# Value projections of a hybrid decoder: both column halves in one pass, with their PSUM banks and copies regrouped

## The chip, the cores and the metric

The kernel runs on one core of one Trainium2 chip. The metric is device time in microseconds, the median of several executions. The engines are TensorE (PE; its weight loads are listed apart, as PEld), VectorE (DVE), ScalarE (ACT), GpSimd (POOL) and SyncE (SP, which issues most DMAs).

## The reference

One layer of a hybrid decoder: 512 prompt rows and 8 sample rows of width 1024 are normalised and multiplied by one wide input matrix. Its columns feed a Mamba-2 branch and a dilated window attention with three head groups of eight heads of 64. The part that matters here:

```python
hn = _rmsnorm(x, norm_w)
u = hn @ w_in
z_ssd, xbc, dt_raw, q, k, v, z_att, g_ssd, g_att = jnp.split(u, _split_points(), axis=-1)
...
q = _rope(_rmsnorm(q.reshape(b, t, ATT_HEADS, ATT_HEAD_DIM), q_norm_w), pos)
k = _rope(_rmsnorm(k.reshape(b, t, ATT_HEADS, ATT_HEAD_DIM), k_norm_w), pos)
v = v.reshape(b, t, ATT_HEADS, ATT_HEAD_DIM)
...
alpha = jax.nn.softmax(jnp.stack(lses, axis=-1), axis=-1)
o = jnp.einsum('bthdg,bthg->bthd', jnp.stack(outs, axis=-1).astype(F32), alpha)
o = o.reshape(b, t, D_ATT) * jax.nn.silu(z_att.astype(F32))
```

The values `v` are projected, kept in head order for the attention, and stored as cache. `alpha` merges the outputs of the three groups.

## The kernel before

**Products.** Activations and weights are split into a high and a low part in fp32r, and each product is three matmuls (high by high, high by low, low by high). The 520 rows (8 sample rows first, `B`, then 512 prompt rows, `T`) make two halves of `HALF` = 260 columns. `KD` = 8 tiles of 128 make the contraction.

**The hand-written order.** `plan()` writes one list of steps, `PLAN`, and each engine's program walks that list and does its own part of each step. Engines meet only at semaphores, so each runs ahead until it has to wait; within an engine the order is that of the list.

**The first phase** goes over six half head groups (x = 0 to 5), each with three weight items: q, k and v. A q or k item is five row tiles (`rows`, t = 0 to 4, 24 matmuls each, L701); tile 4 is the sample rows. A v item is four steps. Before, step `("vcols", i, unit, hf)` makes one unit (128 channels) for one half: 24 matmuls into one bank (L714). Behind each such step stands a slot of follow-up work for older tiles: exponentials of the attention (`exps`), the norm of the row tile before (`norm`), the square of the present one (`copy`), the transpose of an older one (`turn`, PE L737, copied by ACT at L1221 into qT or kT), then the v work, then score, transpose and value matmuls of the attention (L749, L761, L770, L775, L790, L794).

**The v work.** `vcopy` on ACT copies a finished half out of its bank into `vT` (for hf = 0 also the 8 sample columns). Every copy on ACT is listed at L1221, that of a weight cast too. From x = 2 the copy writes with a stride (dilated groups). `vturn` (PE L725, L728) transposes a unit one or two steps later, and `vrows` (DVE L1700, L1706) copies it to `vv` and `qS`. The cast of the next weights is an ACT cast to `wH` and a DVE subtraction to `wL` (L1603). The cast for item i + 1 waits for the end of item i - 1.

**Three banks in a ring.** `row_ring()` hands out banks 0, 1 and 2 in turn to row tiles, halves of v and v transposes. `Bank.take` makes PE wait until all earlier users of the bank have been freed. A row tile's bank is freed by DVE after its `qn` instruction (L1726, slot of the following tile), a v half by ACT after its copies, a v transpose by DVE. A v item takes six places of the ring before, in the order half (0,0), half (0,1), half (1,0), transpose 0, half (1,1), and after the next item's first row tile transpose 1.

**The merge.** After the phase, the gate units `za` are projected (L667, an inner loop over the two halves). Then maxima and sums of the three groups are transposed into `merge_banks` (PE L812) and copied by DVE, maxima and sums in turn, group by group (L1803). `merge_banks` lists three banks for the maxima and three for the sums. Next comes a loop over 24 cached key blocks (`key`: transposes L830, ACT copy to KT, scores L843). Into its first eight rounds one tile each of `("za", 1)` unit 1 is woven (six matmuls of L667); `cm_bank` puts that unit into banks 2 and 3.

Of the kernel before, what the change touches and what calls it, by code (L numbers as in the profile page):

```python
# [25 lines left out]
P = 128  # L26
D = 1024
T = 512
B = 8
R = B + T  # L30
HALF = R // 2
KD = D // P
SLOT = 2048
NT = T // P
# [46 lines left out]
ITEMS = weight_items()  # L81
# [17 lines left out]
def plan():  # L99


    out = [("squares",), ("split", 0), ("init",)]
# [29 lines left out]
    rows = []  # L132
# [4 lines left out]
    def slot(j):  # L137

        def step(op, ago):
            if 0 <= j - ago < len(rows):  # L140
                i, t = rows[j - ago]
                if ITEMS[i][0] != "v" and (op != "turn" or t < NT):
                    out.append((op, i, t))

        mine = at.get(j, [])
        out.extend(x for x in mine if x[0] == "exps")
        step("roped", 2)
        step("norm", 1)
        step("copy", 0)
        step("turn", 3)  # L150
        if j < len(rows) and ITEMS[rows[j][0]][0] == "v":
            out.append(("vcopy", rows[j][0], rows[j][1] // 2, rows[j][1] % 2))
        for ago, op in ((1, "vturn"), (1, "vrows")):
            if 0 <= j - ago < len(rows) and ITEMS[rows[j - ago][0]][0] == "v" and rows[j - ago][1] % 2:
                out.append((op, rows[j - ago][0], rows[j - ago][1] // 2))
        out.extend(x for x in mine if x[0] != "exps")
# [8 lines left out]
    j = len(rows)  # L165
    for unit in range(2):
        za_uses.append(proj("za", 0, unit=unit))
        _, i, units = out.pop()
# [20 lines left out]
    n, piece = B * NG, pieces()  # L189
# [97 lines left out]
def row_ring():  # L287

    out, c = {}, 0
    for step in PLAN:  # L290
        if step[0] == "rows":
            out["row", step[1], step[2]] = c % 3
            c += 1
        elif step[0] == "vcols":
            out["col", step[1], step[2], step[3]] = c % 3
            c += 1
        elif step[0] == "vturn":
            out["vturn", step[1], step[2]] = c % 3
            c += 1
    return out  # L300
# [67 lines left out]
def hybrid_kernel(nc, xT, wpack, params, consts, sel_in, state_conv, ssm_in, caches,  # L368
                  y_out, tail_out, ssmp_out, kvp_out, ssms_out, kvs_out):
    ctx = ExitStack()  # L370
    with ctx:
# [3 lines left out]
        def sb(name, shape, dt=F32):  # L375
# [36 lines left out]
        vT = a1.tile("vT", [P, 2, T + B])  # L412
# [116 lines left out]
        banks = [Bank(ctx.enter_context(nc.psum_tensor(f"bank{i}", [P, 512], F32)),  # L529
                      sem(f"filled{i}"), sem(f"freed{i}")) for i in range(8)]  # L530
# [23 lines left out]
        S = {n: sem("s_" + n) for n in names}  # L554
        ends = {}
# [19 lines left out]
        def wslot(w, i):  # L575
            k, n = SHAPES.get(ITEMS[i][0], (KD, 2 * P))
            return w[:, i % 2, 0:k * n].rearrange("p (k n) -> p k n", k=k)
# [36 lines left out]
        def col_bank(i, unit, hf):  # L614

            return banks[ROW_RING["col", i, unit, hf]]
# [10 lines left out]

            return banks[((7, 5) if i < 2 else (7, 6) if i < SPREAD_FIRST else (4, 6))[i % 2]]

        merge_banks = [banks[i] for i in (2, 6, 0, 3, 7, 1)]  # L630
        block = ctx.enter_context(nc.Block())


# [1 line left out]
        def _(pe):  # L635
# [38 lines left out]
            for step in PLAN:  # L674
                op, a = step[0], step[1:]
                if op == "barrier":
                    barrier()
                elif op == "init":
# [3 lines left out]
                    for hf in range(2):  # L682
                        banks[hf].take(pe, ("ms", hf))
                        pe.matmul(banks[hf].tile[:, 0:HALF], ones[:, :], xsq[:, 0, hf * HALF:(hf + 1) * HALF],
                                  start=True, stop=True).then_inc(banks[hf].filled, 1)
                elif op == "proj":
                    i = a[0]
# [3 lines left out]
                elif op == "rows":  # L691

                    i, t = a
                    pe.wait_ge(S["weight_low_ready"], i + 1)
                    bk = row_bank(i, t)
                    bk.take(pe, ("row", i, t))
                    for kk in range(KD):
                        if i == t == 0:
                            pe.wait_ge(S["x_low_ready"], kk + 1)
                        for n, (x, w) in enumerate(((xH, wH), (xL, wH), (xH, wL))):  # L700
                            mm = pe.matmul(bk.tile[:, 0:HC], x[:, kk, row_columns(t)], wslot(w, i)[:, kk, :],  # L701
                                           start=(kk == 0 and n == 0), stop=(kk == KD - 1 and n == 2))
# [2 lines left out]
                        ends[i] = (bk.filled, bk.uses["row", i, t])  # L705
                elif op == "vcols":

                    i, unit, hf = a
                    pe.wait_ge(S["weight_low_ready"], i + 1)
                    bk = col_bank(i, unit, hf)  # L710
                    bk.take(pe, ("col", i, unit, hf))
                    for k in range(KD):
                        for n, (w, x) in enumerate(((wH, xH), (wH, xL), (wL, xH))):
                            mm = pe.matmul(bk.tile[:, 0:HALF], wslot(w, i)[:, k, unit * P:(unit + 1) * P],  # L714
                                           x[:, k, hf * HALF:(hf + 1) * HALF], start=(k == n == 0), stop=(k == KD - 1 and n == 2))
                    mm.then_inc(bk.filled, 1)
                    ends[i] = (bk.filled, bk.uses["col", i, unit, hf])
                elif op == "vturn":

                    i, unit = a  # L720
                    pe.wait_ge(S["v_columns_kept"], 4 * (i // 3) + 2 * unit + 2)
                    bk = turn_bank(i, unit)
                    bk.take(pe, ("vturn", i, unit))
                    for t in range(NT):
                        mm = pe.transpose(bk.tile[:, t * P:(t + 1) * P], vT[:, unit, t * P:(t + 1) * P], ident)  # L725
# [3 lines left out]
                elif op == "turn":  # L729

                    i, t = a
# [4 lines left out]
                    for hp in range(2):  # L736
                        mm = pe.transpose(banks[6].tile[:, hp * P:(hp + 1) * P], st[:, t, hp * P:(hp + 1) * P], ident)  # L737
                    mm.then_inc(banks[6].filled, 1)
                elif op == "scores" and a[0] % 2 == 0:
                    n = a[0]  # L740
                    x, m = divmod(n, HH)
# [4 lines left out]
                    for t in range(NT):  # L746
                        for e in range(2):
                            o, bk = HD * e, score_bank(n + e)
                            mm = pe.matmul(bk.tile[:, t * P:(t + 1) * P], qT[o:o + HD, x % 2, m // 2, t * P:(t + 1) * P],  # L749
                                           kT[o:o + HD, x % 2, m // 2, t * P:(t + 1) * P], start=True, stop=True)  # L750
                            if t == NT - 1:
                                mm.then_inc(bk.filled, 1)
                elif op == "prev" and a[0] % 2 == 0:
                    n = a[0]
                    x, m = divmod(n, HH)
                    for e in range(2):
                        score_bank(n + e).take(pe, ("Sp", n + e))
                    for t in range(1, NT):
                        for e in range(2):
                            o, bk = HD * e, score_bank(n + e)  # L760
# [4 lines left out]
                elif op == "probs":  # L765
                    n = a[0]
# [10 lines left out]
                elif op == "values" and a[0] % 2:  # L777
                    n = a[0]
# [436 lines left out]
        def _(act):  # L1215
# [4 lines left out]
            def cp(out, in_):  # L1220
                return nc.scalar.copy(out, in_)  # L1221

            def free(bk):
                act.sem_inc(bk.freed, 1)
# [10 lines left out]
            for step in PLAN:  # L1235
# [94 lines left out]
                        act.wait_ge(S["head_sums_ready"], n - 1)  # L1330
                    A(sq[0:rows, n % 2, :], bk.tile[0:rows, 0:HC], ACT.Square, scale=HD ** -0.5).then_inc(S["qk_squared"], 1)
                elif op == "vcopy":
                    i, unit, hf = a
                    x = i // 3
                    if x > 0 and hf == 0:
                        turn_bank(i - 3, unit).full(act, ("vturn", i - 3, unit))
                        banks[6].full(act, ("vs", i - 3, unit))
                    bk = col_bank(i, unit, hf)
                    bk.full(act, ("col", i, unit, hf))
                    c0, c1 = ((0, HALF - B), (HALF - B, T))[hf]  # L1340
                    src = bk.tile[:, B * (1 - hf):HALF]
                    if x < 2:
                        ins = cp(vT[:, unit, c0:c1], src)
                    else:
                        by_class = vT[:, unit, 0:T].rearrange("p (r j) -> p j r", r=NT)
                        ins = cp(by_class[:, c0 // NT:c1 // NT, :], src.rearrange("p (j r) -> p j r", r=NT))
                    if hf == 0:
                        ins = cp(vT[:, unit, T:T + B], bk.tile[:, 0:B])
                    ins.then_inc(S["v_columns_kept"], 1)
                    act.wait_ge(S["v_columns_kept"], 4 * x + 2 * unit + hf + 1)  # L1350
                    free(bk)
                elif op == "norm":
                    i, t = a
                    n = qk_count(i, t)
# [793 lines left out]
```

## Time and profile before

| what | value |
|---|---|
| median of 3 runs | 1161.99 us (1161.68 to 1163.43) |
| the profiled execution's own time | 1161.99 us |
| its span in the profile | 1160.2 us |
| PE busy | 1051.2 us, 91% |
| DVE, ACT, POOL busy | 690.0, 527.6 and 235.9 us |
| mean granted TensorE clock | 0.947 |
| chain that ended last | PE 62%, DVE 14%, ACT 12% |

The span is the time from the first to the last instruction in the profile; 1.8 us of the measured time lie around it. An engine's busy share is an average over the phases. Where TensorE's clock is granted at 0.50 it runs at 1.2 GHz, at 1.00 at 2.4 GHz. Idle time of PE inside a phase where the others are fast is time of the kernel; idle time on ACT mostly is not.

### The profile page before, as it was taken

The numbers are of one execution on the slowest core, as the hardware profiler recorded it, in microseconds if no ns is written. First come the engines' busy times: TensorE is split into PE (matmuls) and PEld (weight loads), VectorE is DVE, ScalarE is ACT, GpSimd is POOL, SyncE is SP. The second block draws the span as 40 slices with busy tenths as digits, with TensorE's granted clock in tenths as the row PEclk, the third lists the DMA queues.
The fourth block names the chain that finished last, engine by engine and source line by source line (L and its number), as shares of the span: only waits on it lengthen the run. The fifth ranks groups of instructions, "written<-read, shape, count | busy, mean of one in ns | idle before, by whom it ended". The sixth has DMA issues, their size and how long they took to land.

```text
span 1160.2 us, 22371 instructions
## 1 busy us (share of the span) xinstructions
PE 1051.2 (91%) x8834; PEld 997.9 (86%) x8834; DVE 690.0 (59%) x1082; ACT 527.6 (45%) x1266; POOL 235.9 (20%) x293
## 2 busy tenths in 40 slices
PE   3999888898989999887999999999998999699998
PEld 2988777888888899677998998998998998599998
DVE  6856465474756383356677776776754565833432
ACT  5344454464646543004555546556543765621210
POOL 0312122222222000000221121221210789400000
PEclk9999998898999999557999999999999999889999
DMA  9542344236341166252245354443566998233221
GB/s 355 218 173 110 119 169 176 74 126 239 124 168 55 34 209 242 79 203 112 111 169 220 118 217 166 187 178 136 223 233 268 366 358 331 96 143 109 74 101 47
DMA packets 30312, 198.31 MB, mean 171 GB/s; under 512 B 4536, under 2 KB 6808, under 8 KB 20704
## 3 DMA queue, kind: packets, MB, share of 16 engines
q1 hardware_dynamic: 25712, 183.35, 42.0%
q0 software_dynamic: 4496, 13.54, 3.0%
q8 instruction: 70, 1.15, 0.4%
q14 instruction: 34, 0.28, 0.1%
HBM read 180.16 MB, written 104.70 MB: 246 GB/s over the span
## 4 chain that ended last, share of the span: by engine, by line
PE 62%; DVE 14%; ACT 12%; issue 6%; DMA 3%; POOL 3%; SPq 0%; DVEq 0%; ACTq 0%; POOLq 0%
PE bank L667 34%; PE bank L701 7%; PE bank L714 4%; ACT wH L1221 3%; ACT Sx L1385 2%; DVE cacc L1624 2%; PE bank L889 2%; PE bank L843 2%; PE bank L963 1%; DMA slot<-in_state_ssm 1%; POOL outer L1201 1%; PE bank L981 1%; POOL slot L1206 1%; PE bank L955 1%; DVE yL L2029 1%
## 5 line engine op out<-in xcount | busy, mean ns | idle before, releaser
L667 PE MATMUL bank<-xH,wH 128*128 128x260 f32 x976 | 206.5, 293 | 9.3 <-DVEq L1547 6.7
L1603 DVE TENSOR_TENSOR wL<-w_raw,wH 128x2048 fp32r<-128x2048 f32 (+1 forms) x63 | 144.0, 2285 | 107.0 <-ACT wH L1221 105.4
L667 PE MATMUL bank<-xH,wL 128*128 128x260 f32 x976 | 197.9, 285 | 0.0
L667 PE MATMUL bank<-xL,wH 128*128 128x260 f32 x976 | 197.6, 284 | 0.0
L667 PEld LDWEIGHTS bank<-xH,wH 128*128 128x128 f32 x976 | 151.8, 191 | 17.1 <-issue 14.3
L701 PE MATMUL bank<-wH,xH 128*128 128x256 f32 x480 | 145.1, 302 | 20.5 <-DVEq L1547 13.4
L1221 ACT CAST wH<-w_raw 128x2048 fp32r<-128x2048 f32 (+1 forms) x63 | 119.1, 1891 | 97.2 <-PE bank L667 85.1
L667 PEld LDWEIGHTS bank<-xH,wL 128*128 128x128 f32 x976 | 151.9, 190 | 0.0
L667 PEld LDWEIGHTS bank<-xL,wH 128*128 128x128 f32 x976 | 151.9, 190 | 0.0
L701 PE MATMUL bank<-wL,xH 128*128 128x256 f32 x480 | 139.1, 290 | 0.0
L701 PE MATMUL bank<-wH,xL 128*128 128x256 f32 x480 | 138.9, 289 | 0.0
L701 PEld LDWEIGHTS bank<-wH,xH 128*128 128x128 f32 x480 | 94.9, 198 | 26.7 <-issue 22.1
L701 PEld LDWEIGHTS bank<-wH,xL 128*128 128x128 f32 x480 | 95.2, 198 | 0.0
L701 PEld LDWEIGHTS bank<-wL,xH 128*128 128x128 f32 x480 | 95.0, 198 | 0.0
L1162 POOL TENSOR_TENSOR t<-qn,ropeB 128x128 f32<-128x128 f32 (+1 forms) x120 | 60.6, 525 | 159.4 <-DVE qn L1726 158.8
L1624 DVE SCALAR_TENSOR_TENSOR cacc<-buf,wcv,cacc 128x544 f32<-128x544 f32 x72 | 56.5, 784 | 17.7 <-ACT cacc L1298 15.5
L1385 ACT ACTIVATE Sx<-Sx,nm 128x128 f32<-128x128 f32 x96 | 37.3, 390 | 48.5 <-DVE nm L1761 32.2
L714 PE MATMUL bank<-xH,wH 128*128 128x260 f32 x192 | 58.2, 303 | 0.0
L1473 ACT ACTIVATE Lb<-bank,nac 128x128 f32<-128x128 f32 x128 | 36.5, 368 | 43.7 <-PE bank L941 40.5
L1189 POOL TENSOR_TENSOR Eb<-Eb,CT 128x512 f32<-128x512 f32 x32 | 54.0, 1706 | 11.6 <-ACT Eb L1464 11.6
L714 PE MATMUL bank<-xL,wH 128*128 128x260 f32 x192 | 55.9, 291 | 0.0
L667 PE MATMUL bank<-yH,wH 128*128 128x260 f32 x256 | 52.8, 288 | 3.4 <-DVE yL L2032 3.4
(290 smaller groups left out, 2147.6 us busy)
## 6 DMA issues: line engine op xcount, KB each, us to landing
w_raw<-in_weights SPq DMA_DIRECT2D x62, 1024.0 KB, 5.2
out_kvs<-in_cache SPq DMA_DIRECT2D x16, 2044.0 KB, 10.9
ring<-in_cache SPq DMA_DIRECT2D x48, 256.0 KB, 3.1
slot<-in_state_ssm SPq DMA_DIRECT2D x16, 512.0 KB, 5.6
out_ssm_s<-slot POOLq DMA_DIRECT2D x16, 512.0 KB, 6.2
out_kvs<-in_cache SPq DMA_DIRECT2D x8, 508.0 KB, 6.5
out_kvp<-st POOLq DMA_DIRECT2D x18, 128.0 KB, 2.4
out_kvp<-vv POOLq DMA_DIRECT2D x18, 128.0 KB, 5.3
```

The lines of the kernel that those rows point to most:

```text
L667: mm = pe.matmul(bk[hf].tile[:, 0:HALF], wslot(w, i)[:, k, s * P:(s + 1) * P], x[:, k, hf * HALF:(hf + 1) * HALF], start=(k == 0 and n == ...
L701: mm = pe.matmul(bk.tile[:, 0:HC], x[:, kk, row_columns(t)], wslot(w, i)[:, kk, :], start=(kk == 0 and n == 0), stop=(kk == KD - 1 and n = ...
L714: mm = pe.matmul(bk.tile[:, 0:HALF], wslot(w, i)[:, k, unit * P:(unit + 1) * P], x[:, k, hf * HALF:(hf + 1) * HALF], start=(k == n == 0), ...
L843: mm = pe.matmul(banks[6].tile[:, c:c + B + 1:B], KT[:, n % 2, hp, :], qd[:, q0, :], start=True, stop=True, skip_group_check=True)
L889: mm = pe.matmul(banks[7].tile[o:o + HD, hp * B + b:hp * B + b + 1], ring[:, m % RING, h * HD:(h + 1) * HD], pTs[:, g, h, b:b + 1], start= ...
L1162: ins = nc.gpsimd.tensor_tensor(o[:, :, y, :], v[:, :, 1 - y, :], rb, ALU.mult)
L1189: nc.gpsimd.tensor_tensor(Eb[:, u % 2, e, :], Eb[:, u % 2, e, :], CT[:, 0:T], ALU.mult).then_inc(S["scaled_c_ready"], 1)
L1221: return nc.scalar.copy(out, in_)
L1385: ins = A(Sx[:, n % 2, t, :], Sx[:, n % 2, t, :], ACT.Exp, bias=nm[:, n % 2, t:t + 1], accum_out=lst[:, g, t, h:h + 1])
L1473: ins = A(Lb[:, e, c, :], banks[5 + e].tile[:, c * P:(c + 1) * P], ACT.Exp, bias=nac[:, c, n:n + 1])
L1603: TT(wL[:, i % 2, 0:k * n], raw[:, i % 2, 0:k * n], wH[:, i % 2, 0:k * n].bitcast(F32), ALU.subtract)\
L1624: ins = STT(out=cacc[:, :], in0=bb[:, w:w + CONV], scalar=wcv[:, cu, w:w + 1], in1=cacc[:, :], op0=ALU.mult, op1=ALU.add)
```

## The change

A v step no longer makes one half over all eight contraction tiles. `("vcols", i, unit, part)` makes four contraction tiles for both halves, alternating between two banks, so that both halves of a unit end together with part 1. `vcopy` comes once per unit, in the slot of part 1, with three copies (252, 260 and 8 columns) and one semaphore step, and frees both banks. `row_ring` gives both banks of a unit at its part 0. `merge_banks` is reordered. The number of matmuls and their operands stay.

```diff
-        if j < len(rows) and ITEMS[rows[j][0]][0] == "v":
-            out.append(("vcopy", rows[j][0], rows[j][1] // 2, rows[j][1] % 2))
-        for ago, op in ((1, "vturn"), (1, "vrows")):
+        for ago, op in ((0, "vcopy"), (1, "vturn"), (1, "vrows")):
...
-        elif step[0] == "vcols":
-            out["col", step[1], step[2], step[3]] = c % 3
-            c += 1
+        elif step[0] == "vcols" and step[3] == 0:
+            for hf in range(2):
+                out["col", step[1], step[2], hf] = (c + hf) % 3
+            c += 2
...
-        merge_banks = [banks[i] for i in (2, 6, 0, 3, 7, 1)]
+        merge_banks = [banks[i] for i in (0, 6, 2, 1, 7, 3)]
...
-                    i, unit, hf = a
+                    i, unit, part = a
                     pe.wait_ge(S["weight_low_ready"], i + 1)
-                    bk = col_bank(i, unit, hf)
-                    bk.take(pe, ("col", i, unit, hf))
-                    for k in range(KD):
+                    bk = [col_bank(i, unit, hf) for hf in range(2)]
+                    for k in range(4 * part, 4 * part + 4):
                         for n, (w, x) in enumerate(((wH, xH), (wH, xL), (wL, xH))):
...
+                            for hf in range(2):
+                                if k == n == 0:
+                                    bk[hf].take(pe, ("col", i, unit, hf))
+                                mm = pe.matmul(bk[hf].tile[:, 0:HALF], wslot(w, i)[:, k, unit * P:(unit + 1) * P],
+                                               x[:, k, hf * HALF:(hf + 1) * HALF], start=(k == n == 0), stop=(k == KD - 1 and n == 2))
+                                if k == KD - 1 and n == 2:
+                                    mm.then_inc(bk[hf].filled, 1)
+                    if part:
+                        ends[i] = (bk[1].filled, bk[1].uses["col", i, unit, 1])
...
-                    pe.wait_ge(S["v_columns_kept"], 4 * (i // 3) + 2 * unit + 2)
+                    pe.wait_ge(S["v_columns_kept"], 2 * (i // 3) + unit + 1)
...
+                    b0.full(act, ("col", i, unit, 0))
+                    b1.full(act, ("col", i, unit, 1))
+                    first = HALF - B
                     if x < 2:
-                        ins = cp(vT[:, unit, c0:c1], src)
+                        cp(vT[:, unit, 0:first], b0.tile[:, B:HALF])
+                        cp(vT[:, unit, first:T], b1.tile[:, 0:HALF])
...
+                    cp(vT[:, unit, T:T + B], b0.tile[:, 0:B]).then_inc(S["v_columns_kept"], 1)
+                    act.wait_ge(S["v_columns_kept"], 2 * x + unit + 1)
+                    free(b0)
+                    free(b1)
```

## Rows read from the trace of the kernel before

**Rows 1.** The page: span, and busy time with instruction counts.
```profile
span 1160.2 us, 22371 instructions
...
PE 1051.2 (91%) x8834; PEld 997.9 (86%) x8834; DVE 690.0 (59%) x1082; ACT 527.6 (45%) x1266; POOL 235.9 (20%) x293
```
**Rows 2.** Waits between 45 and 390 us: total us, times, longest us.
```profile
ACT vT L1221 <- PE bank L714: 24.8, 11, 3.0
```
**Rows 3.** Timeline of PE (start us, us): gate unit, inner loop over halves.
```profile
387.95 0.40 PE L667 MATMUL bank<-xH,wH 128*128 128x260 f32 x2
388.19 0.40 PE L667 MATMUL bank<-xL,wH 128*128 128x260 f32 x2
```
**Rows 4.** Timeline, v item of x = 0: around half (1,0).
```profile
63.18 0.28 PE L714 MATMUL bank<-xL,wH 128*128 128x260 f32 x1
...
63.75 0.38 ACT L1221 COPY vT<-bank 128x260 f32<-128x260 f32 x1
...
66.15 0.44 ACT L1221 COPY vT<-bank 128x252 f32<-128x252 f32 x2 [2.02 <-PE bank L714]
```
**Rows 5.** Timeline, end of that v item and the next q item.
```profile
69.23 0.28 PE L714 MATMUL bank<-xH,wL 128*128 128x260 f32 x1
69.35 0.28 PE L701 MATMUL bank<-wH,xH 128*128 128x256 f32 x1
...
69.55 0.38 ACT L1221 COPY vT<-bank 128x260 f32<-128x260 f32 x1 [2.97 <-PE bank L714]
...
70.10 1.91 ACT L1221 CAST wH<-w_raw 128x2048 fp32r<-128x2048 f32 x1 [0.17 <-ACT vT L1221]
...
72.05 2.29 DVE L1603 TENSOR_TENSOR wL<-w_raw,wH 128x2048 fp32r<-128x2048 f32 x1 [4.35 <-ACT wH L1221]
...
78.29 0.94 PE L761 MATMUL bank<-kT,qT 64*128 64x128 f32 x12 [1.26 <-DVEq L1547]
```
**Rows 6.** Timeline, v item of x = 1: its first step.
```profile
115.06 0.29 PE L714 MATMUL bank<-xL,wH 128*128 128x260 f32 x1
...
117.85 0.42 DVE L1726 TENSOR_TENSOR qn<-bank,rst 128x256 f32<-128x256 f32 x1 [1.40 <-ACT rst L1360]
...
123.88 0.90 PE L775 MATMUL bank<-con,Sx 128*128 128x128 f32 x3 [4.51 <-ACTq L1224]
```
**Rows 7.** Timeline, v items with strided copies: x = 3, then x = 4.
```profile
264.48 0.61 ACT L1221 COPY vT<-bank 128x252 f32<-128x252 f32 x2 [1.64 <-PE bank L714]
...
310.70 0.29 PE L714 MATMUL bank<-xL,wH 128*128 128x260 f32 x1
...
311.93 0.42 DVE L1726 TENSOR_TENSOR qn<-bank,rst 128x256 f32<-128x256 f32 x1 [0.27 <-ACT rst L1360]
...
318.21 0.44 PE L737 MATMUL bank<-con,st 128*128 128x128 f32 x2 [1.05 <-DVE st L1743]
...
319.41 0.62 ACT L1221 COPY vT<-bank 128x260 f32<-128x260 f32 x1
...
319.82 0.28 PE L714 MATMUL bank<-xL,wH 128*128 128x260 f32 x1
```
**Rows 8.** All copies into vT: min/median/max in ns, first and last start.
```profile
L1221 ACT COPY vT<-bank x36: 171/376/628, 60.7 to 384.0; 128x252 f32<-128x252 f32 x12, 128x8 f32<-128x8 f32 x12, 128x260 f32<-128x260 f32 x12
```
**Rows 9.** Timeline of the merge: sums of the first and the last group copied, and PE.
```profile
413.53 0.68 DVE L1803 COPY lT<-bank 8x512 f32<-8x512 f32 x1
...
414.41 0.48 PE L667 MATMUL bank<-xH,wH 128*128 128x260 f32 x2 [0.73 <-DVEq L1547]
...
417.98 1.05 DVE L1803 COPY lT<-bank 8x512 f32<-8x512 f32 x1
```
**Rows 10.** Stretches: us, busy us (instructions) of each engine, granted clock, DMA.
```profile
123.80:127.20 3.40, 3.32 (x16) 3.33 (x17) 2.19 (x6) 1.02 (x3) 1.75 (x4) 0.52 1.54 602
192.20:199.00 6.80, 5.57 (x26) 5.57 (x27) 2.63 (x7) 2.29 (x8) 2.17 (x4) 0.50 1.01 401
...
434.00:462.00 28.00, 28.00 (x248) 28.00 (x247) 10.07 (x9) 10.01 (x15) 0.00 (x0) 1.00 0.69 245
```

More of the change, by code:

```diff
@@ L706, in _ @@
                 elif op == "vcols":
-                    i, unit, hf = a
+                    i, unit, part = a
                     pe.wait_ge(S["weight_low_ready"], i + 1)
-                    bk = col_bank(i, unit, hf)
-                    bk.take(pe, ("col", i, unit, hf))
-                    for k in range(KD):
+                    bk = [col_bank(i, unit, hf) for hf in range(2)]
+                    for k in range(4 * part, 4 * part + 4):
                         for n, (w, x) in enumerate(((wH, xH), (wH, xL), (wL, xH))):
[L714 to L717, printed above, removed]
+                            for hf in range(2):
[7 more added lines that the diff above has]
+                        ends[i] = (bk[1].filled, bk[1].uses["col", i, unit, 1])
                 elif op == "vturn":
                     i, unit = a
-                    pe.wait_ge(S["v_columns_kept"], 4 * (i // 3) + 2 * unit + 2)
+                    pe.wait_ge(S["v_columns_kept"], 2 * (i // 3) + unit + 1)
                     bk = turn_bank(i, unit)
@@ L1332, in _ @@
                 elif op == "vcopy":
-                    i, unit, hf = a
+                    i, unit = a
                     x = i // 3
-                    if x > 0 and hf == 0:
+                    if x > 0:
                         turn_bank(i - 3, unit).full(act, ("vturn", i - 3, unit))
                         banks[6].full(act, ("vs", i - 3, unit))
[L1338 to L1341, printed above, removed]
+                    b0, b1 = (col_bank(i, unit, hf) for hf in range(2))
+                    b0.full(act, ("col", i, unit, 0))
+                    b1.full(act, ("col", i, unit, 1))
+                    first = HALF - B
                     if x < 2:
-                        ins = cp(vT[:, unit, c0:c1], src)
+                        cp(vT[:, unit, 0:first], b0.tile[:, B:HALF])
+                        cp(vT[:, unit, first:T], b1.tile[:, 0:HALF])
                     else:
                         by_class = vT[:, unit, 0:T].rearrange("p (r j) -> p j r", r=NT)
[L1346 to L1351, printed above, removed]
+                        cp(by_class[:, 0:first // NT, :], b0.tile[:, B:HALF].rearrange("p (j r) -> p j r", r=NT))
+                        cp(by_class[:, first // NT:P, :], b1.tile[:, 0:HALF].rearrange("p (j r) -> p j r", r=NT))
+                    cp(vT[:, unit, T:T + B], b0.tile[:, 0:B]).then_inc(S["v_columns_kept"], 1)
+                    act.wait_ge(S["v_columns_kept"], 2 * x + unit + 1)
+                    free(b0)
+                    free(b1)
                 elif op == "norm":
```

## The prediction

> **What bounds the kernel now.** I read the page first. PE is busy for 1051.2 of 1160.2 us, and it issues one weight load for each matmul, 8834 of both [rows 1]. So most time that PE stands still in a dense phase is time of the kernel, unless a wait that it has anyway swallows it. The list of waits for the first phase comes next: what it says of the v work is that ACT waits 24.8 us, 11 times, for the v matmuls [rows 2]. That is ACT waiting for PE; making ACT wait less there gives nothing by itself. Last I read the timeline around each place where the new ring makes PE take a bank, and asked who frees that bank and when. The reader is to see in those rows that before, every bank of a v item had long been free, and that PE went from a v step to the next without a gap: the last v matmul starts at 69.23, the first of the next q tile at 69.35 [rows 5].
>
> **The matmuls themselves.** 576 matmuls of L714 now alternate between two banks, as the gate projections do. There a pair takes 0.24 us (387.95 to 388.19) [rows 3], that is 0.12 each; in a v step the neighbours are 0.12 us apart too (69.23 to 69.35) [rows 5]. I cost this edit at zero. The Trainium skill ("TensorE: Matmul & The Clock Gate", section "Step-by-step: what each phase is for") says that decoupled loads let one load a weight once and multiply repeatedly. By that, the new order, which uses each weight tile twice in a row, could do with half of its loads. The page of the profile shows as many loads as matmuls, in code that already has that order.
>
> **Ring places, worked out.** Call the first place of a v item c (mod 3). Before: halves (0,0), (0,1), (1,0) at c, c+1, c+2, transpose 0 at c+3, half (1,1) at c+4. After: c and c+1 at the first step, c+2 and c+3 at the third, transpose 0 at c+4; the following row tile keeps c+5 and transpose 1 keeps c+6. That makes three new waits per v item. Behind the waiting matmul on PE stands everything that PE does later.
>
> **Wait A, first step.** Its second matmul takes c+1, the bank of k row tile 3, one step (3 us) earlier than before. DVE frees it after `qn`. For x = 0, `qn` is done just as the step begins: nothing. For x = 1 the second matmul stood at 115.06 and `qn` ends at 117.85 + 0.42 = 118.27, plus 0.2 for the release: a wait of 3.4 us. But PE later in that slot waits 4.51 us for ACT until 123.88 [rows 6], and ACT's chain there (exponentials, then the copy of an earlier transpose) needs nothing from the delayed step. So it is hidden for x = 1, and for x = 2, which has the same pattern. For x = 4 the second matmul stood at 310.70 and the bank comes free at 311.93 + 0.42 + 0.2 = 312.55: 1.85 us. The cover is a wait of only 1.05 us for DVE at 318.21 [rows 7]. What is left is 0.8 us, for x = 3, 4 and 5 alike: 2.4 us. Without that cover it would be 5.5.
>
> **Wait B, third step.** Its second matmul takes c+3, the bank of half (0,0), which ACT now frees only after three copies that begin when step two has ended. How long three copies take: the pair of 252 and 8 columns takes 0.44 us plain and 0.61 strided [rows 4, 7]; the one of 8 columns takes 0.17 of it [rows 8], so 0.27 and 0.44 before the next starts. A 260 copy adds 0.28 and 0.45. In all 0.72 plain, 1.06 strided, and 0.1 for the release. For x = 0: the copies can start at 63.75, the bank is free at 64.57, the matmul stood at 63.18 [rows 4]: 1.4 us. For x = 4: 319.41 + 1.16 = 320.57 against 319.82 [rows 7]: 0.75, and x = 3 and 5 the same. Read in the same way, x = 1 gives 0.35 and x = 2 gives 0.65. What A has delayed moves both ends of B together. Sum 1.4 + 0.35 + 0.65 + 3 x 0.75 = 4.65 us. No wait of PE follows closely enough to hide it: what follows (transpose 0, the fourth step, then the weight casts) hangs on these matmuls.
>
> **Wait C, after the fourth step.** The next q tile takes c+5, the bank of half (1,0), freed only after the three copies at the end. PE waits 0.9 us or, strided, 1.2. But the path on from here goes through ACT and DVE: the copy at 69.55, the weight cast at 70.10, the subtraction at 72.05, then score work on DVE, for which PE waits at 78.29 (1.26 us) [rows 5]. PE's own delay sinks in that wait, which is as long or longer in the other items; the chain's does not. The chain gets longer by three copies less the one 260 copy it had: 0.72 - 0.38 = 0.34 plain, 1.06 - 0.62 = 0.44 strided. Sum 2 x 0.34 + 4 x 0.44 = 2.4 us. After x = 5 no weight chain but ACT's release of a bank to the first gate unit sets the time, by the same 0.44.
>
> **What the copies give back.** ACT does the same 36 copies, and no longer copies in the first and third slot. The only one ahead of something on the path is the first at x = 1 and 2; PE there is released before that copy. Zero.
>
> **The merge banks.** The order in which DVE copies is unchanged: group 0, 1, 2, maxima and sums in turn. The woven gate unit takes banks 2 and 3. Before, these were group 0's: its sums are copied at 413.53 to 414.21, and PE's matmul starts at 414.41, 0.2 us later. Now they are group 2's, whose sums are copied last, 417.98 to 419.03. PE's matmul moves to 419.2: 4.8 us [rows 9]. Queued behind it is the whole loop over the cached keys, where PE is busy 28.00 of 28.00 us at full clock [rows 10], so nothing is made up; DVE's merge work, delayed with it, has slack there. The new banks 0 and 1 for group 0 let PE transpose earlier, but DVE, which copies after its own earlier work, does not start earlier. Bounds: 0 if PE had other work, 4.8 as the copies stand; I take 4.8.
>
> **The clock.** While PE stands still the clock can be cut: after the 4.51 us idle, 3.4 us ran at 0.52 with 16 matmuls, and after its twin at x = 2, 6.8 us ran at 0.50 with 26 [rows 10]. A matmul then takes 3.4 / 16 = 0.21 instead of 0.12 us, so these two cost about 16 x 0.09 = 1.4 and 26 x 0.09 = 2.3 us. Now the same idle time is split in two by A; the cut may fall on the first v step, where time is free. That would give back up to 3.7 us. On the other side the 4.8 us of the merge are as long as those idles; a cut behind them costs 0.8 to 1.6 us, since a round of the key loop has 18 matmuls, takes 28 x 18 / 248 = 2.03 us [rows 10], and only its six of 260 columns are long ones: 6 x 0.09 = 0.5 us a round, and 3.4 to 6.8 us hold some one and a half to three rounds. I take half of the gain and a middle cost: -1.85 + 1.2, about -0.6. The Trainium skill (same page, section "Why this matters for your kernels") warns of idle gaps between bursts of matmuls; it speaks against this change, which adds some, and agrees in kind with the two stretches above.
>
> **Sum.** A 2.4 + B 4.65 + C 2.4 + merge 4.8 - clock 0.6 = 13.65 us. The profiled execution itself took 1162.0 us, which is also the median. Forecast 1162.0 + 13.65 = 1175.7 us, slower by 1.2%.
>
> **Rivals.** (1) The v waits come as said, but the merge wait is hidden or shorter, and the clock gains its full 3.7: 9.45 - 3.7 = 5.75 us, 1167.8. Against it: PE has no slack in the key loop. Chance 0.13. (2) PE's delays are not absorbed: A in full at x = 3 to 5 (3 x 1.05 = 3.15 more) and clock cuts at each merge and v item (2 to 4 more): 1180.9 to 1182.9. For it: after both long idles that the rows show, the clock fell. Chance 0.13. (3) The waits cancel against one another within 0.2% (about 2.3 us, what a measurement here can tell from no change): it needs the ring order I worked out to be wrong at B and C or later waits to swallow both. 1162, chance 0.06. (4) Faster: the pairs of v matmuls share their weights. At full clock 260 columns take at least 260 / 2.4 GHz = 0.108 us, against 0.12: 576 x 0.012 = 7 us off, 1155. It decides only if the waits on the path are below 4.7 us, that is, if both the merge and most of A to C are covered. Against it: rows 3 already show this order, at 0.12. The Trainium skill's rule quoted above is this one. Chance 0.05. The forecast has 0.63.
>
> **Range.** From 1167.5 (rival 1) to 1182 (rival 2 but its end). Cases 3 and 4 lie below. Faster by over 0.2%: 0.05, within 0.2%: 0.06, slower: 0.89.
>
> **What would show it.** PE at L714 waits for DVE (ring bank after `qn`) 3.4 us at x = 1 and 2 and 1.8 us at x = 3 to 5, none at x = 0; then for ACT about 1.4 us at x = 0 and 0.3 to 0.8 later. At L701 (first q tile after a v item) PE waits for ACT 0.9 to 1.2 us, five times. The waits at L775 shrink by about 3.4 us at x = 1 and 2. The first L667 after the merge transposes waits 5.5 us for DVE instead of 0.73. The wrong points would be a clock that behaves otherwise, a matmul pitch below 0.12, or a key loop that catches up.

## The result, and the profile after

| | before | changed |
|---|---|---|
| median | 1161.84 us (4 runs) | 1217.52 us (4 runs, 1212.89 to 1220.96) |
| ratio | | 1.0477, 95% interval 1.0432 to 1.0521 |
| span of the profiled execution | 1160.2 us | 1214.2 us |
| mean granted clock | 0.947 | 0.907 |

Slower, as forecast, but by 4.8% instead of 1.2%; the measured time is far above the range. The page of the changed kernel: span, busy times, and the granted clock of TensorE in 40 equal slices of 30 us.

```profile
span 1214.2 us, 22371 instructions
...
PE 1099.2 (91%) x8834; PEld 1044.2 (86%) x8834; DVE 692.5 (57%) x1082; ACT 525.9 (43%) x1266; POOL 236.0 (19%) x293
...
PEclk9998998998999955555699999999999899889999
```
Beside [rows 1]: the same instruction counts, and DVE, ACT and POOL busy for the same time. Only PE is busy longer, by 48 us. An engine that does the same work in more time has been slowed itself. The 5s in the clock row (slices 15 to 19, from 425 to 577 us) say where.

Next, the waits of PE from 45 to 420 us in the changed kernel (total us, times, longest us). Its lines lie one to four away from those of before: L700 is the row tiles, L715 the value steps, L778 the transposes L775.

```profile
PE bank L715 <- DVEq L1551: 11.1, 5, 3.2
PE bank L700 <- DVEq L1551: 8.7, 5, 2.7
PE bank L778 <- ACTq L1227: 8.2, 6, 3.5
PE bank L700 <- ACTq L1227: 6.0, 5, 1.3
PE bank L715 <- ACTq L1227: 4.3, 6, 1.3
```
The first, fourth and fifth rows are waits A, C and B of the prediction. Before, PE waited for nothing at the value steps, and 16.8 us, six times, at the transposes (here 8.2). Here are the three for x = 1, in order of time: wait A, the wait that covers it, and wait B.

```profile
118.97 0.59 PE L715 MATMUL bank<-xH,wH 128*128 128x260 f32 x1 [3.16 <-DVEq L1551]
124.47 0.55 PE L778 MATMUL bank<-con,Sx 128*128 128x128 f32 x3 [0.49 <-ACTq L1227]
129.60 0.39 PE L715 MATMUL bank<-xH,wH 128*128 128x260 f32 x1 [0.30 <-ACTq L1227]
```
Against [rows 6], the 4.51 us before the transposes have shrunk to 0.49, and they run at nearly the same time (124.47, before 123.88). The wait of 3.16 us was hidden.

Then the merge. DVE's last copy of the sums, and what PE does from there on: the woven gate tile (L666, before L667), the key transposes (L833) and the scores (L846).

```profile
424.45 1.04 DVE L1807 COPY lT<-bank 8x512 f32<-8x512 f32 x1
...
425.69 0.77 PE L666 MATMUL bank<-xH,wH 128*128 128x260 f32 x2 [5.61 <-DVEq L1551]
426.26 0.64 PE L666 MATMUL bank<-xL,wH 128*128 128x260 f32 x2
426.69 0.64 PE L666 MATMUL bank<-xH,wL 128*128 128x260 f32 x2
427.13 1.05 PE L833 MATMUL bank<-con,ring 128*128 128x128 f32 x4
427.98 1.71 PE L846 MATMUL bank<-qd,KT 128*128 128x2 f32 x8
429.54 0.78 PE L666 MATMUL bank<-xH,wH 128*128 128x260 f32 x2
```
One round of the kernel before, for comparison:

```profile
434.90 0.49 PE L667 MATMUL bank<-xH,wH 128*128 128x260 f32 x2
435.23 0.40 PE L667 MATMUL bank<-xL,wH 128*128 128x260 f32 x2
435.47 0.40 PE L667 MATMUL bank<-xH,wL 128*128 128x260 f32 x2
435.71 0.60 PE L830 MATMUL bank<-con,ring 128*128 128x128 f32 x4
436.14 0.95 PE L843 MATMUL bank<-qd,KT 128*128 128x2 f32 x8
436.96 0.49 PE L667 MATMUL bank<-xH,wH 128*128 128x260 f32 x2
```
The wait is 5.61 us, as forecast (0.73 in [rows 9]). But a round takes 429.54 - 425.69 = 3.85 us; before, 436.96 - 434.90 = 2.06. Every kind of matmul is slow: the four transposes take 0.85 instead of 0.43 us until the next group, the eight scores 1.56 instead of 0.82. The later rounds hold six matmuls of 260 columns too, from other units than the gate's. The stretch of the key loop, before and then after (us, busy us and instructions of PE, PEld, DVE, ACT and POOL, granted clock, DMA share, GB/s):

```profile
414.40:463.00 48.60, 48.59 (x426) 48.60 (x427) 28.57 (x31) 19.36 (x30) 0.00 (x0) 1.00 0.65 225
```
```profile
425.60:517.00 91.40, 91.31 (x426) 91.34 (x427) 24.55 (x27) 19.59 (x30) 0.00 (x0) 0.50 0.35 118
```
The same 426 matmuls take 48.6 us at a granted clock of 1.00 (2.4 GHz) and 91.4 us at 0.50 (1.2 GHz). PE counts as busy throughout in both.

From the timelines of the two profiled executions, the difference by stretch:

| stretch | before | after | difference |
|---|---|---|---|
| to the first merge transpose | 410.33 | 416.86 | +6.5 |
| from there to the score transposes behind the key loop (L851) | 56.7 | 104.9 | +48.2 |
| from there to the decay transposes (L899) | 64.0 | 64.0 | 0.0 |
| from there to the end | 629.2 | 628.4 | -0.7 |

The sum is 54.0, the difference of the spans. In the first stretch the changed execution was lucky by 1.4 us: its first weight cast began at 11.17 instead of 12.56 us, when the first weights had landed. Counted from that cast, the value part cost 7.9 us in this pair. One pair says little, though: from the first cast to the first merge transpose, five profiled executions with the old value part (before and four of the runs below) took 396.7 to 399.1 us, and four with the new one 400.9 to 407.1. The means are 6.7 us apart.

### The profile page after: what moved, and what is told of

It is laid out like the page before. It is cut to its first block, busy times and chain, and to the rows that moved or that the text cites. A ratio compares the mean times of both kernels' runs of the same rounds, so it can differ in the third digit from the quotient of the medians.

```text
span 1214.2 us, 22371 instructions
## 1 busy us (share of the span) xinstructions
PE 1099.2 (91%) x8834; PEld 1044.2 (86%) x8834; DVE 692.5 (57%) x1082; ACT 525.9 (43%) x1266; POOL 236.0 (19%) x293
## 4 chain that ended last, share of the span: by engine, by line
PE 65%; DVE 14%; ACT 10%; issue 5%; POOL 2%; DMA 2%; SPq 0%; DVEq 0%; ACTq 0%; POOLq 0%
PE bank L666 34%; PE bank L700 6%; PE bank L715 6%; PE bank L846 3%; ACT wH L1224 3%; ACT Sx L1389 2%; DVE cacc L1628 2%; PE bank L892 2%; PE bank L833 2%; PE bank L966 1%; DVE yL L2033 1%; PE bank L984 1%; PE bank L958 1%; DMA out_ssm_s<-slot 1%; POOL outer L1204 1%
## 5 line engine op out<-in xcount | busy, mean ns | idle before, releaser
L666 PE MATMUL bank<-xH,wH 128*128 128x260 f32 x976 | 213.6, 301 | 15.6 <-DVEq L1551 12.6
L666 PE MATMUL bank<-xH,wL 128*128 128x260 f32 x976 | 203.3, 291 | 0.0
L666 PE MATMUL bank<-xL,wH 128*128 128x260 f32 x976 | 203.0, 291 | 0.0
L666 PEld LDWEIGHTS bank<-xH,wH 128*128 128x128 f32 x976 | 157.5, 197 | 23.4 <-issue 20.6
L700 PE MATMUL bank<-wH,xH 128*128 128x256 f32 x480 | 145.9, 304 | 22.0 <-DVEq L1551 9.0
L666 PEld LDWEIGHTS bank<-xL,wH 128*128 128x128 f32 x976 | 157.6, 197 | 0.0
L666 PEld LDWEIGHTS bank<-xH,wL 128*128 128x128 f32 x976 | 157.4, 197 | 0.0
L700 PE MATMUL bank<-wL,xH 128*128 128x256 f32 x480 | 139.6, 291 | 0.0
L700 PE MATMUL bank<-wH,xL 128*128 128x256 f32 x480 | 139.5, 291 | 0.0
L700 PEld LDWEIGHTS bank<-wH,xH 128*128 128x128 f32 x480 | 95.2, 198 | 29.0 <-issue 24.5
L700 PEld LDWEIGHTS bank<-wH,xL 128*128 128x128 f32 x480 | 95.8, 200 | 0.0
L700 PEld LDWEIGHTS bank<-wL,xH 128*128 128x128 f32 x480 | 95.6, 199 | 0.0
L715 PE MATMUL bank<-xH,wH 128*128 128x260 f32 x192 | 46.0, 313 | 15.4 <-DVEq L1551 11.1
L666 PE MATMUL bank<-yH,wH 128*128 128x260 f32 x256 | 52.3, 286 | 2.5 <-DVE yL L2036 2.5
L666 PE MATMUL bank<-yL,wH 128*128 128x260 f32 x256 | 51.9, 284 | 0.0
```

The source lines that it names most:

```text
L666: mm = pe.matmul(bk[hf].tile[:, 0:HALF], wslot(w, i)[:, k, s * P:(s + 1) * P], x[:, k, hf * HALF:(hf + 1) * HALF], start=(k == 0 and n == ...
L715: mm = pe.matmul(bk[hf].tile[:, 0:HALF], wslot(w, i)[:, k, unit * P:(unit + 1) * P], x[:, k, hf * HALF:(hf + 1) * HALF], start=(k == n == ...
```

## The experiments

Each was timed side by side with the kernel before on the same chip, whose median was 1163.95 us beside the first four runs, 1163.35 beside merge_burst, v_by_halves and the two sample runs, and 1163.62 beside the last two. A cost in us that stands with its interval is the ratio times 1161.84.

| run | edit | median us | ratio (95% interval) |
|---|---|---|---|
| v_part_alone | changed kernel, old merge banks | 1171.87 | 1.0057 (1.0031 to 1.0084) |
| merge_banks_alone | kernel before, new merge banks | 1212.39 | 1.0416 (1.0401 to 1.0432) |
| merge_group1 | kernel before, PE waits for group 1 | 1207.79 | 1.0388 (1.0362 to 1.0414) |
| merge_wait_filled | changed kernel, merge wait filled | 1172.76 | 1.0081 (1.0052 to 1.0109) |
| merge_burst | changed kernel, burst behind the wait | 1178.23 | 1.0122 (1.0094 to 1.0149) |
| v_by_halves | v_part_alone without interleaving | 1164.60 | 1.0010 (0.9996 to 1.0023) |
| samples_waits_filled | kernel before, sample waits filled | 1159.42 | 0.9953 (0.9937 to 0.9970) |
| samples_all_filled | the same, and in the value loop | 1179.32 | 1.0141 (1.0106 to 1.0176) |
| phase1_waits_filled | kernel before, first-phase waits filled | 1150.54 | 0.9886 (0.9856 to 0.9916) |
| long_waits_filled | first-phase and sample waits filled, and two more | 1147.33 | 0.9849 (0.9813 to 0.9885) |

**v_part_alone and merge_banks_alone** part the change in two.

```diff
# v_part_alone, against the changed kernel
-        merge_banks = [banks[i] for i in (0, 6, 2, 1, 7, 3)]
+        merge_banks = [banks[i] for i in (2, 6, 0, 3, 7, 1)]
# merge_banks_alone, against the kernel before
-        merge_banks = [banks[i] for i in (2, 6, 0, 3, 7, 1)]
+        merge_banks = [banks[i] for i in (0, 6, 2, 1, 7, 3)]
```


> The change with the old merge banks: interleaved value steps, their ring and their grouped copies, and no longer wait at the merge. Theory A (the merge wait and the clock that falls behind it make most of the loss): the value part alone costs 6.5 to 9 us, so 1168.5 to 1171 us, and the key loop runs at granted clock 1.00 with rounds of 2.05 us. Theory B (the value part sets the clock of the later phase, or costs more than its own waits): above 1190 us, and the key loop is still at 0.50.

> The kernel before with the new order of the merge banks and nothing else. Theory A: the woven gate tile waits 5.5 us for DVE, the clock falls to 0.50 behind it and stays there for the whole key loop, 24 rounds of 3.86 instead of 2.05 us: 4.8 + 43.4 = 48 us, so about 1210 us. Theory B: only the 4.8 us of the wait and a cut of 3 to 7 us, 1167 to 1169 us.

Measured: the value part alone costs 0.57%, that is 6.6 us (3.6 to 9.8); the six bank numbers alone cost 4.16%, 48.3 us (46.6 to 50.2). The sum, 54.9, accounts for the loss of 55.4 us. Theory A holds in both; the value part's median lies 0.9 us above the range expected for it. The granted clock in the key loop, first v_part_alone, then merge_banks_alone:

```profile
424.00:472.00 48.00, 48.00 (x424) 48.00 (x422) 27.92 (x31) 19.36 (x30) 0.00 (x0) 1.00 0.67 228
```
```profile
420.00:511.00 91.00, 91.00 (x425) 91.00 (x426) 24.36 (x27) 19.64 (x30) 0.00 (x0) 0.50 0.35 119
```

**merge_wait_filled** leaves the wait where it is and gives PE something to do in it.

```diff
                     it = ITEMS[i]
+                    if a[0] == ITEM_AT["za", 1] and a[1:] == ((1,), 0):
+                        pe.wait_ge(banks[5].freed, banks[5].frees)
+                        for _ in range(46):
+                            pe.matmul(banks[5].tile[:, 0:HALF], wslot(wH, i)[:, 0, P:2 * P], xH[:, 0, 0:HALF], start=True, stop=True)
```


> The changed kernel with 46 extra matmuls of 260 columns into the idle bank 5 during the merge wait; their results are never read. Theory A (what costs is that TensorE stands still, and the clock with it): the wait still ends at the same copy, but the key loop runs at clock 1.00, so 1217.5 - 43.4 = about 1174 us. Theory B (the new banks make the key loop slow by themselves, through its bank traffic or its DMAs): no change, 1217 us.

Measured: 1172.76 us, 45 us less than the changed kernel, with 46 more matmuls. The woven tile still begins as late against the merge transposes (8.93 us behind the first of them, 8.83 in the changed kernel), but PE has idled only 0.25 us before it, and the key loop runs at full clock:

```profile
425.51 0.48 PE L666 MATMUL bank<-xH,wH 128*128 128x260 f32 x2 [0.25 <-DVEq L1555]
...
426.00:474.00 48.00, 48.00 (x423) 48.00 (x423) 23.90 (x27) 19.19 (x30) 0.00 (x0) 1.00 0.64 221
```
So neither the banks nor the DMAs make the loop slow; the standstill ahead of it does. What the wait itself costs, with the clock held, is seen in the traces: from the first merge transpose to the score transposes behind the key loop this run takes 61.6 us and v_part_alone 56.9, so 4.7 us, near the 4.8 forecast. The whole times agree with that but do not show it: 1.0081 against 1.0057 is 2.8 us by the centres, and the intervals allow anything from nothing to 7.

**merge_group1** shortens the wait by one group.

```diff
-        merge_banks = [banks[i] for i in (2, 6, 0, 3, 7, 1)]
+        merge_banks = [banks[i] for i in (0, 2, 6, 1, 3, 7)]
```


> The kernel before with merge banks (0, 2, 6, 1, 3, 7): the woven gate tile waits for group 1's copies instead of group 0's or group 2's, so TensorE stands still for about 3.1 us (before 0.73, after 5.6). If a standstill of that length already lets the clock fall: 2.4 + 40 us or more, about 1205 us. If only the longer one does: 2.4 us, 1164.4 us.

Measured: 1207.79 us. The clock falls here as well. The woven tile, and the loop behind it:

```profile
414.62 0.77 PE L667 MATMUL bank<-xH,wH 128*128 128x260 f32 x2 [3.24 <-DVEq L1547]
...
415.00:506.00 91.00, 91.00 (x427) 91.00 (x426) 26.23 (x29) 19.64 (x30) 0.00 (x0) 0.50 0.36 119
```
Behind a wait of 3.24 us the clock fell in this execution, and behind one of 0.73 us, in the kernel before, it did not; all executions of this run are that slow (1206.47 to 1211.96 us). Runs between these two were not made.

**merge_burst** asks whether the loop could be slow by itself once the clock is down.

```diff
+                    if a[0] == ITEM_AT["za", 1] and a[1:] == ((1,), 0):
+                        pe.wait_ge(banks[3].freed, banks[3].frees)
+                        pe.wait_ge(banks[5].freed, banks[5].frees)
+                        for _ in range(40):
+                            pe.matmul(banks[5].tile[:, 0:HALF], wslot(wH, i)[:, 0, P:2 * P], xH[:, 0, 0:HALF], start=True, stop=True)
```


> The changed kernel with 40 extra matmuls of 260 columns after the merge wait has ended, before the key loop; their results are never read. Theory A (the key loop keeps whichever clock it is entered with): the clock rises in the burst and stays, 5 to 9 us for the burst and 43 us back, about 1180 us. Theory B (the key loop cannot hold the full clock behind such a standstill): 1217.5 + 9, about 1226 us.

Measured: 1178.23 us, 39 us less than the changed kernel. The burst (L693), and the two stretches:

```profile
421.85 6.70 PE L693 MATMUL bank<-xH,wH 128*128 128x260 f32 x40 [5.56 <-issue]
...
419.00:430.00 11.00, 8.15 (x55) 8.18 (x56) 5.64 (x8) 0.26 (x1) 0.00 (x0) 0.70 0.00 2
430.00:470.00 40.00, 40.00 (x352) 40.00 (x352) 21.21 (x22) 17.17 (x27) 0.00 (x0) 1.00 0.69 244
```
PE stood still as long as in the changed kernel and the clock fell, but during the 40 long matmuls it came back (at about 425.7 us, 3.9 us into them), and then the same loop kept it. In every trace here the key loop keeps the level it is entered with, to its end: 1.00 in before, v_part_alone, merge_wait_filled and merge_burst, 0.50 in the changed kernel, merge_banks_alone and merge_group1.

**v_by_halves** keeps the grouped copies and the new ring places and undoes only the interleaving. The edit is shown against v_part_alone, in part.

```diff
-                    i, unit, part = a
+                    i, unit, hf = a
                     pe.wait_ge(S["weight_low_ready"], i + 1)
-                    bk = [col_bank(i, unit, hf) for hf in range(2)]
-                    for k in range(4 * part, 4 * part + 4):
+                    bk = col_bank(i, unit, hf)
+                    bk.take(pe, ("col", i, unit, hf))
+                    for k in range(KD):
...
```


> The value part with the old merge banks, the new ring places and the grouped copies, but each value step again makes one half over all eight contraction tiles. Theory A (the two waits inside the value steps come only from taking two banks at a step's start): at L714's place TensorE waits for nothing, only the wait for the first q tile and the longer copy chain stay, 2.4 us, so a ratio of about 1.002 to the kernel before. Theory B (grouping the copies is what costs): the full loss of the value part, a ratio of about 1.006.

Measured: ratio 1.0010 (0.9996 to 1.0023). The first three of its waits of PE from 45 to 400 us (L774 is the transposes, L700 the row tiles):

```profile
PE bank L774 <- ACTq L1223: 16.8, 6, 4.7
PE bank L700 <- DVEq L1547: 8.8, 5, 2.7
PE bank L700 <- ACTq L1223: 6.0, 5, 1.3
```
Waits A and B are gone, wait C (6.0 us, five times, up to 1.3) is there, and it hardly reaches the end of the kernel. No other row of that list lies at a value step. Most of the value part's cost comes from what the interleaving brings, taking two banks at the start of a step; its matmuls themselves follow one another as before (see below).

**samples_waits_filled and samples_all_filled** try the same means on the kernel before, between the key loop and the end of the sample part, where the clock is at 0.50 in any case.

```diff
+            def filler(bank, count):
+                pe.wait_ge(banks[bank].freed, banks[bank].frees)
+                for _ in range(count):
+                    pe.matmul(banks[bank].tile[:, 0:HALF], xH[:, 0, 0:P], xH[:, 0, 0:HALF], start=True, stop=True)
...
                 elif op == "samplemax":
+                    filler(4, 22)
...
+                    if a[0] == 4:
+                        filler(5, 8)
...
                 elif op == "ownvalues":
+                    filler(4, 20)
...
# samples_all_filled only, ahead of every round of the value loop
+                    filler(5, 2)
```


> The kernel before with 50 extra matmuls of 260 columns into idle banks in three waits between the key loop and the value loop of the sample rows (22 ahead of the transposes of the scores, 8 ahead of one merge product, 20 ahead of the own values); results never read. If the clock then stays at 1.00 through the value loop (34 us at 0.50 before): up to 15 us faster, 1148 us. If the value loop lets it fall by itself: within 3 us of before.

> The same, and two extra matmuls of 260 columns ahead of each of the 24 rounds of the value loop. If two such matmuls a round hold the clock: the loop's rounds of 1.4 us shrink towards 0.7 + 0.24 us, about 10 us faster, 1153 us. If they do not: each costs 0.22 us at the low clock, 24 x 2 x 0.22 = 10 us slower.

Measured: 0.47% faster and 1.41% slower. The end of the stretch ahead of the value loop in samples_waits_filled, with the loop's first matmuls from 478.71 us on; then the stretch of the value loop, in the one and in the other:

```profile
477.00:479.60 2.60, 2.60 (x67) 2.45 (x66) 0.00 (x0) 0.00 (x0) 0.00 (x0) 1.00 0.00 0
```
```profile
480.00:515.00 35.00, 29.55 (x392) 25.50 (x392) 14.29 (x25) 2.72 (x4) 0.00 (x0) 0.50 0.53 164
```
```profile
480.00:515.00 35.00, 35.00 (x333) 27.59 (x333) 5.52 (x8) 0.00 (x0) 0.00 (x0) 0.50 0.42 123
```
Both are at 0.50. The value loop, whose matmuls have one column, does not hold the clock here even though it is entered at 1.00, and two long matmuls a round do not change that; they only take time, and twice what was expected: the part from the score transposes to the decay transposes takes 81.9 instead of 62.6 us, 0.80 a round instead of 0.44. The hope of 1148 us fell. Where the 0.47% (5.5 us, 3.5 to 7.3) of samples_waits_filled comes from is not shown: between those two places its trace is only 1.4 us shorter than that of before (62.6 against 64.0), and 3.0 us of the difference lie behind them, where nothing was changed and where the traces of all runs differ by up to 8 us (626.2 to 634.3).

**phase1_waits_filled and long_waits_filled** fill the long waits that the kernel before has.

```diff
                     if n < SLOTS:
+                        if n % 2 == 0:
+                            filler(3, (26, 35, 28, 37)[n // 2])
                         banks[6].take(pe, ("Tp", n))
...
                     bk = row_bank(i, t)
+                    if i >= 9 and i % 3 == 0 and t == 2:
+                        filler(5, 28)
                     bk.take(pe, ("row", i, t))
...
# long_waits_filled adds the fillers of samples_waits_filled, and
+                    if a == (ITEM_AT["bc", 0], (1,)):
+                        filler(5, 24)
...
                 elif op == "dtrows":
+                    filler(4, 62)
```


> The kernel before with extra matmuls of 260 columns into idle banks in its seven long waits of the first phase (26, 35, 28 and 37 ahead of the transposes L775 that wait for ScalarE, 28 ahead of the third q row tile of each of the last three half groups); results never read. If the cuts of the clock there come from TensorE standing still: the six cuts of the first phase, 27.3 us at 0.50 in all, go, each matmul of 260 columns in them takes 0.12 instead of 0.21 us, 8 to 12 us faster, about 1153 us. If the cuts have another cause, they stay, and the time is that of before or up to 3 us more.

> The same, with the 50 extra matmuls of the sample part, 24 ahead of the second B/C unit and 62 in the 8.1 us wait for the decay rows. Added to the above, if standing still is the cause: 4 us from the sample part and up to 9 us from the 17.1 us at 0.50 around the decay rows, about 1142 us. Otherwise no faster than the sample part alone, 1158 us.

Measured: 1.14% and 1.51% faster than before. The first phase of the kernel before, then of phase1_waits_filled:

```profile
45.00:400.00 355.00, 315.57 (x2693) 301.95 (x2692) 211.14 (x378) 180.30 (x539) 83.26 (x160) 0.96 0.36 136
```
```profile
45.00:400.00 355.00, 339.60 (x3005) 324.74 (x3004) 215.03 (x389) 185.36 (x546) 83.28 (x160) 1.00 0.38 143
```
In the same 355 us, 312 more matmuls were done, 210 of them filling, and the clock is at 1.00 throughout. The six cuts of before in that stretch sum to 30.7 us at 0.50, not 27.3 as the expectation has it. The decay transposes, behind the sample part, begin at 518.0 instead of 531.0 us, about the whole gain of 13 us. One of the waits, at x = 1, before 4.51 us (L677 are the filling matmuls, L784 the transposes):

```profile
117.75 3.40 PE L677 MATMUL bank<-xH 128*128 128x260 f32 x27
121.47 0.55 PE L784 MATMUL bank<-con,Sx 128*128 128x128 f32 x3 [0.31 <-ACTq L1233]
```
Filling the sample waits and two more as well (24 matmuls ahead of the second B/C unit, 62 ahead of the decay rows) gave 1147.33 us, a smaller gain than the 1142 expected. The difference to phase1_waits_filled lies within the intervals of the two, so no gain of the further fillings is shown here.

## Why the prediction was wrong, step by step

- **The matmuls and shared weights.** Right to cost them at zero: as many loads as matmuls (8834 each), and in the changed kernel a pair of L715 at full clock takes 0.24 us (125.10 to 125.34), that is 0.12 for each matmul as before. Rival 4 fell.
- **Wait A.** Forecast 3.4 us at x = 1 and 2 and 1.85 at x = 3 to 5; measured 3.16, 3.15, 1.60, 1.60 and 1.61, as idle time of PE. The cover at x = 1 is in the rows above. At x = 3 to 5 the cover, a wait of 1.05 to 1.08 us for DVE, is gone as forecast, which leaves 0.5 us each in place of 0.8.
- **Wait B.** Forecast 1.4, 0.35, 0.65 and three times 0.75; measured 1.27, 0.30, 0.63, 0.70, 0.70 and 0.69.
- **Wait C.** Forecast 0.9 and 1.2; measured 1.00, 1.02 and three times 1.34. The prediction's own rows give the first of these better than it did: 69.55 + 0.72 + 0.1 - 69.35 = 1.02. The effect on the end, forecast at 2.4 us, was 1.2 us (-0.5 to 2.7) in v_by_halves. In both kernels PE waits for DVE some 10 us later; at 220 us, for one, that wait shrank from 3.71 to 2.69 us, so that only 0.3 of the 1.34 was left.
- **Value part as a whole.** A + B + C was 9.45 us, less 1.85 for the clock, so 7.6; measured 6.6 us (3.6 to 9.8). Of the clock's part the move was right: at x = 1 and 2 the cuts came earlier (from 118.5 and 186.8 us on, before 123.9 and 192.2), on the step that is covered. But a new one came at 313.1 us, and the low stretches of the first phase sum to 30.7 us in both profiled executions. Over more executions they vary: 30.7 to 37.5 us in five with the old value part, 13.7, 27.3, 30.7 and 34.1 us in four with the new one. That leans the way of the forecast, but the size of this term stays open.
- **The merge wait.** Forecast 4.8 us on top of 0.73; measured 5.61 - 0.73 = 4.9. The place, the banks and the releasing copy were right.
- **The clock behind it: the step that failed.** The term for the merge reads "a cut behind them costs 0.8 to 1.6 us", with "6 x 0.09 = 0.5 us a round" for some one and a half to three rounds, and a middle cost of 1.2 was taken. The cut was forecast, its size was missed: 24 rounds x (3.85 - 2.05) = 43 us. Two assumptions in that term were wrong. First, that the clock comes back after 3.4 to 6.8 us, as in [rows 10]: those stretches were followed by dense steps of 24 long matmuls, and the key loop is no such work; it stayed at 0.50 to its end. Second, that only the 260-column matmuls slow down: the short transposes and the two-column scores took twice as long too, so that a round loses 1.8 us and not 0.5. The first error alone would have made 24 x 0.5 = 12 us; it takes both to reach 43. merge_banks_alone shows that the loss needs only the wait at the merge, merge_wait_filled that it goes when the clock is held: 1172.76 us is then within 3 us of the forecast of 1175.7.
- **Rivals and range.** Rivals 1 and 3 needed waits that cancel or are hidden; the merge wait was neither. Rival 2 spoke of clock cuts at the merge, but priced them together with those of the value steps at 2 to 4 us. With 43 us in place of 1.2 the sum would have been 1162.0 + 13.65 + 42 = 1217.7 us, against 1217.52 measured. That the two agree within 0.2 us is luck: the measured loss is known to 5 us either way, and the terms of A and C were each about 1 us too large. The row that could have warned was there, in the clock slices of the page of before:

```profile
PEclk9999998898999999557999999999999999889999
```
The two 5s cover 464 to 522 us, and there PE was busy 44.4 of 55 us (465 to 520) at a granted clock of 0.50. I read the clock only where dense work follows.

## What to carry to other kernels

A wait on TensorE has two prices: its own length, and what the lowered clock costs the work behind it. Before pricing the second, look at what that work is: behind the waits of the first phase, and in the burst of merge_burst, dense long matmuls ran at full clock again after 3.4 to 6.8 us, while a loop with many short or narrow ones stayed at half speed to its end. If a standstill ahead of such a loop can't be avoided, filling it with matmuls that nobody reads can be worth far more than they cost (here 46 of them gave back 45 us), and a reordering of banks deserves a look at who takes each bank next, not only at who had it before.

## What the runs showed of the hardware

- The same loop of 24 rounds ran at a granted clock of 1.00 or 0.50 for its whole length, by the level at which it was entered: 48.6 or 91.4 us for 426 matmuls. I had expected it to recover. The profile shows PE busy 91.31 of 91.40 us there, so PE being busy by the profile does not say that the clock will rise. The Trainium skill ("TensorE: Matmul & The Clock Gate", section "What's actually happening") says that the default is throttled and that activity releases the throttle; the burst agrees (40 long matmuls, then 1.00), while the key loop does not agree plainly: it stayed at 0.50 for 91.4 us with PE busy.
- At 0.50, matmuls of 128 columns and even of two columns took about twice their time (0.43 to 0.85 us for four transposes, 0.82 to 1.56 for eight scores): the whole engine is slower, not only the streaming of long operands.
- Why the round does not raise the clock stays open. No run here parts the transposes from the two-column scores.
- 210 matmuls that nobody reads, in seven waits of the first phase, removed all of its clock cuts (30.7 us at 0.50 in before) and made the kernel 1.1% faster.
